# Scan rounds of a diffusion trunk layer: the last-state product and the inner-kernel products come behind the third projection after the scan's input

## The chip, the cores and the metric

The kernel runs on all 8 cores of one Trainium2 chip. Every core runs the same program on its own 1280 tokens: 1024 context tokens (four of the 32 prompt sequences) and 256 latent tokens. The metric is the device time of the slowest core, in microseconds (us). A core has five engines with a queue each: TensorE (PE, matmuls), VectorE (DVE), ScalarE (ACT), GpSimd (POOL) and SyncE (SP, which issues DMAs here). Each works through its instructions in program order and waits on semaphores.

## The reference

One layer with shared weights is applied to context and latent tokens. Cut to what this case touches:

```python
proj = xm @ p['w_in']                     # u | q | k | v | gate_ssm | gate_attn
y_ssm, h_re, h_im = ssm_branch(u, p, h0_re, h0_im)

def ssm_branch(u, p, h0_re, h0_im):
    ug = uf.reshape(bsz, T, SSM_GROUPS, SSM_CH)          # 64 groups x 16 channels
    y = uf * p['ssm_d']
    for d in range(2):                                   # forward, backward
        lam_bar, b_bar = ssm_discretize(...)
        h = ssm_scan(ug, lam_bar, b_bar, h0[:, d], reverse=(d == 1))
        y = y + jnp.real(jnp.einsum('gcp,btgp->btgc', cmat, h)).reshape(bsz, T, D_SSM)
        finals.append(h[:, -1] if d == 0 else h[:, 0])   # last states, an output
    z = jax.nn.gelu(y)
    ...
```

The state has 64 complex numbers per group. The rest of the layer (attention, gates, output projection, a convolutional FFN) comes in later stages and is not touched.

## The kernel before

The stage of the scans ("mix") takes the 64 groups in 8 blocks of 8 groups (`gc`), each block in two directions: 16 rounds, `r = 2 * gc + d`. A sequence of tokens is cut into pieces of 8 steps; a matrix product carries each piece's input into the state (W), a scan of 160 positions runs over the pieces, and two more kinds of products give the output: M (the inner kernel, what happens within a piece) and PC (from the state at the piece's edge). W, M and PC depend only on the weights and are made in each round for the next one.

Beside the scans TensorE works through a list of 164 `fills`: 132 projections (the q, k, v and gate columns, 16 matmuls of 480, 480 or 320 columns each, line 712) and 32 small conditioning products (`wmod`, 32 matmuls of 2 columns, line 701). A round has 10 or 11 of them (`quota`). The order in which fills and scan products follow each other on TensorE is written out by hand in `pe_mix`; `act_mix`, `dve_mix` and `sp_mix` are the same for the other engines.

TensorE in a round r, before the change:

- three fills, with the output products of the last block between them in even rounds from 2 on (`pe_y`, lines 1020 to 1024, into Gelu on ScalarE);
- `pe_wu(r, 2)`: the third group of input products (line 945), named WU2 below; the first two groups were made at the end of the round before;
- a fill, swap B (`pe_swap`, line 897: it exchanges real and imaginary rows of PBst), a fill, the turn of PBst (line 915), a fill, swap C, a fill, the turn of PBsw, a fill, and `pe_wu(r + 1, 0)` and `(r + 1, 1)`, all for round r+1;
- all but one of the remaining fills, `pe_sel` (line 993), the product of the last states, which reads the finished scan Vd of round r and gives VectorE's `tsel` its input, `pe_m` (line 931, M of round r+1, in two halves), and one more fill.

VectorE in a round r: the products of WU's first two groups with the tables (Wd, line 958, and Vd, line 960), `dve_x(r + 1)` (PBst and PCst, lines 818 to 821), the third group, the difference Wd (line 966), the scan (line 973, in backward rounds lines 976 and 978), T (line 981), Ah (985) and Bh (986), then `dve_sel` (`tsel`, line 1001, and two more small ones), the mask of M for r+1 (line 842, two halves) and the tables of sines and cosines for r+1 (lines 864 to 872).

PSUM has 8 banks. `wring` rotates over banks 0 to 3 and serves only the input products. `ring` rotates over banks 4 to 7 and serves everything else of this stage, in TensorE's program order: fills, swaps, turns, `pe_sel`, `pe_m` and the outputs. `Banks.take` adds the wait for the bank's last holder to be read:

```python
    def take(self, e, name, key):
        i = self.ids[self.n % len(self.ids)]
        self.n += 1
        if i in self.held:
            e.wait_ge(*self.book.at(*self.held[i]))
        self.held[i] = (name, key)
```

ScalarE copies fills out of PSUM (line 735), and swaps and turns (906, 923). GpSimd issues the weight loads, one megabyte each, into four buffers.

Of the kernel before, what the change touches and what calls it, by code (L numbers as in the profile page):

```python
# [49 lines left out]
class Book:  # L50
# [16 lines left out]
    def done(self, name, *keys, by=1):  # L67
        n = self.now[name] = self.now.get(name, 0) + by
        for k in keys:
            self.value[name, k] = n  # L70
        return self.sem(name), by

    def at(self, name, key):
        return self.sem(name), self.value.get((name, key), 1 if self.first else None)
# [32 lines left out]
def emit(nc, value, place):  # L107
# [110 lines left out]
    def weights(nm, b, k):  # L218
        n = int(np.prod(IN_SPECS[nm][2:]))
        return wbuf[windex[nm, b] % NS][:, :n].rearrange("p (k n) -> p k n", k=k)  # L220

    def wsem(nm, b):
        return "w%d" % (windex[nm, b] % NS)
# [26 lines left out]
    def meet(e, p):  # L250
        for who in ("pe", "act", "dve", "sp"):
            e.wait_ge(*at("stage_" + who, p))
# [412 lines left out]
    NR = len(rounds)  # L665
# [3 lines left out]
    def v3g(t):  # L669
        return t.rearrange("p (g n) -> p g n", n=128)  # L670

    def vj(t):
        return t.rearrange("p (g j) -> p g j", j=NJ)

    def quota(r):
        return len(fills) * (r + 1) // NR - len(fills) * r // NR
# [11 lines left out]
    def next_fills(who, n):  # L688
        lo = nfill[who]
        nfill[who] = min(lo + n, len(fills))  # L690
        return fills[lo:nfill[who]]

    def pe_fills(e, n):
        for nm, m, ti in next_fills("pe", n):
            if nm == "wmod":
                ps = ring.take(e, "ev_act", (nm, m, ti))
                e.wait_ge(*at(wsem(nm, m), (nm, m)))
                wv = weights(nm, m, 16)
                for mi in range(2):
                    for k in range(16):  # L700
                        mm = e.matmul(ps[:, mi * 2:mi * 2 + 2], lhsT=wv[:, k, mi * 128:(mi + 1) * 128], rhs=scv[:, k, :],
                                      start=(k == 0), stop=(k == 15))
                mm.then_inc(*done("pe_lin", (nm, m, ti), ("w", nm, m)))
                continue
            t0, n_ = TB[ti]
            b, mi = m // 2, m % 2
            if mi == 0 and ti == 0:
                e.wait_ge(*at(wsem(nm, b), (nm, b)))
            wv = weights(nm, b, 16)
            ps = ring.take(e, "ev_act", (nm, m, ti))  # L710
            for k in range(16):
                mm = e.matmul(ps[:, :n_], lhsT=wv[:, k, mi * 128:(mi + 1) * 128], rhs=xm3[:, k, t0:t0 + n_], start=(k == 0), stop=(k == 15))  # L712
            if mi == 1 and ti == 2:
                mm.then_inc(*done("pe_lin", (nm, m, ti), ("w", nm, b)))
            else:
                mm.then_inc(*done("pe_lin", (nm, m, ti)))
# [41 lines left out]
    def pe_u(e, m):  # L758
        b, mi = m // 2, m % 2
        if mi == 0:  # L760
            e.wait_ge(*at(wsem("wu", b), ("wu", b)))
        wv = weights("wu", b, 16)
        for ti, (t0, n_) in enumerate(TB):
            ps = ring.take(e, "ev_act", ("wu", m, ti))
            for k in range(16):
                if m == 0 and ti == 0:
                    e.wait_ge(*at("xm_dve" if k % 2 == 0 else "xm_act", k))
                mm = e.matmul(ps[:, :n_], lhsT=wv[:, k, mi * 128:(mi + 1) * 128], rhs=xm3[:, k, t0:t0 + n_], start=(k == 0), stop=(k == 15))  # L768
            if mi == 1 and ti == 2:
                mm.then_inc(*done("pe_lin", ("wu", m, ti), ("w", "wu", b)))  # L770
            else:
                mm.then_inc(*done("pe_lin", ("wu", m, ti)))
# [120 lines left out]
    def pe_swap(e, w, src, r):  # L893
        for q in range(2):
            ps = ring.take(e, "ss_act", ("sw" + w, r, q))
            e.wait_ge(*at("ss_dve", ("P" + w, r)))
            e.matmul(ps, lhsT=psw_b, rhs=src[:, q * 512:(q + 1) * 512], start=True, stop=True).then_inc(*done("ss_pe", ("sw" + w, r, q)))
# [11 lines left out]
    def pe_turn(e, w, src, r):  # L909
        for q in range(2):  # L910
            ps = ring.take(e, "ss_act", ("W" + w, r, q))
            if w == "sw":
                e.wait_ge(*at("ss_act", ("swB", r, q)))
            for gi in range(4):
                mm = e.matmul(ps[:, gi * 128:(gi + 1) * 128], lhsT=v3g(src)[:, q * 4 + gi, :], rhs=ident_b, start=True, stop=True)
            mm.then_inc(*done("ss_pe", ("W" + w, r, q)))
# [9 lines left out]
    def pe_m(e, r):  # L926
        for q in range(2):
            ps = ring.take(e, "ss_dve", ("mask", r, q))
            e.wait_ge(*at("ss_dve", ("PC", r)))
            for gi in range(4):  # L930
                mm = e.matmul(ps[:, gi * 128:(gi + 1) * 128], lhsT=v3g(PBst)[:, q * 4 + gi, :], rhs=v3g(PCst[r % 4])[:, q * 4 + gi, :],
                              start=True, stop=True)
            mm.then_inc(*done("ss_pe", ("M", r, q)))


    def pe_wu(e, r, t):
        gc, d = rounds[r]
        lo, hi = TRIO[t]
        if d == 0:
            e.wait_ge(*at("ld_u%d" % gc, "all"))  # L940
        for w, src in (("st", Wst), ("sw", Wsw)):
            ps = wring.take(e, "ss_dve", ("WU" + w, r, t))
            e.wait_ge(*at("ss_act", ("W" + w, r, 0 if hi <= 4 else 1)))
            for gl in range(lo, hi):
                mm = e.matmul(ps[:, (gl - lo) * NJ:(gl - lo + 1) * NJ], lhsT=v3g(src)[:, gl, :], rhs=U3[:, gc * GC + gl, :],
                              start=True, stop=True)
        mm.then_inc(*done("ss_pe", ("WU", r, t)))
# [41 lines left out]
    def pe_sel(e, r):  # L989
        gc, d = rounds[r]  # L990
        ps = ring.take(e, "ss_dve", ("sel", r))
        e.wait_ge(*at("ss_dve", ("scan", r)))
        e.matmul(ps[:, 0:GC * 5], lhsT=psw_f, rhs=vj(Vd)[:, :, SEL[d]], start=True, stop=True).then_inc(*done("ss_pe", ("sel", r)))
# [51 lines left out]
    def pe_mix(e):  # L1045
        pe_u(e, 0)
        pe_u(e, 1)
        meet(e, 0)
        pe_swap(e, "B", PBst, 0)
        pe_u(e, 2)  # L1050
        pe_turn(e, "st", PBst, 0)
        pe_u(e, 3)
        pe_swap(e, "C", PCst[0], 0)
        pe_u(e, 4)
        pe_turn(e, "sw", PBsw, 0)
        pe_u(e, 5)
        pe_m(e, 0)
        pe_wu(e, 0, 0)
        pe_wu(e, 0, 1)
        pe_u(e, 6)  # L1060
        pe_u(e, 7)
        for r in range(NR):
            pe_fills(e, 1)
            if r >= 2 and r % 2 == 0:
                pe_y(e, r // 2 - 1, 0)
                pe_fills(e, 1)
                pe_y(e, r // 2 - 1, 1)
                pe_fills(e, 1)
                pe_y(e, r // 2 - 1, 2)
            else:  # L1070
                pe_fills(e, 2)
            pe_wu(e, r, 2)
            pe_fills(e, 1)
            if r + 1 < NR:
                pe_swap(e, "B", PBst, r + 1)
                pe_fills(e, 1)
                pe_turn(e, "st", PBst, r + 1)
                pe_fills(e, 1)
                pe_swap(e, "C", PCst[(r + 1) % 4], r + 1)
                pe_fills(e, 1)  # L1080
                pe_turn(e, "sw", PBsw, r + 1)
                pe_fills(e, 1)
                pe_wu(e, r + 1, 0)
                pe_wu(e, r + 1, 1)
            else:
                pe_fills(e, 4)
            pe_fills(e, quota(r) - 9)
            pe_sel(e, r)
            if r + 1 < NR:
                pe_m(e, r + 1)  # L1090
            pe_fills(e, 1)
        for t in range(3):
            pe_y(e, NG - 1, t)

# [720 lines left out]
    def pe(e):  # L1815
        pe_start(e)
        arrive(e, "pe", 0)
        pe_mix(e)
        step(e, "pe", 1)
        pe_att(e)  # L1820
        step(e, "pe", 2)
        ring.ids = list(range(8))
        pe_merge(e)
        pe_norm2(e)
        pe_up(e)
        pe_down(e)
        pe_final(e)
# [258 lines left out]
```

## Time and profile before

| | |
|---|---|
| median of 3 runs | 2582.64 us (2565.36 to 2864.64) |
| profiled execution, its own time | 2567.23 us |
| span of the profiled execution (slowest core) | 2565.7 us |
| spans of the 8 cores | 2555.5 to 2565.7 us |
| PE busy | 2193.6 us, 85% of the span |
| DVE busy | 1415.1 us, 55% |
| ACT busy | 713.6 us, 28% |
| chain that ended last | PE 73%, DVE 15%, DMA 5%, issue 4% |

The span is the time from the first to the last instruction of a core; the profiled execution's own time is a little longer. "Busy" is the time in which an engine had an instruction in work. The granted clock is what TensorE was allowed to run at, as a share of the upper level of 2.4 GHz; the lower level is 1.2 GHz. The stage of the scans lies between about 274 and 840 us of the span. Times in rows are counted from the span's start.

### The profile page before, as it was taken

The numbers are of one execution on the slowest core, as the hardware profiler recorded it, in microseconds if no ns is written. First come the engines' busy times: TensorE is split into PE (matmuls) and PEld (weight loads), VectorE is DVE, ScalarE is ACT, GpSimd is POOL, SyncE is SP. The second block draws the span as 40 slices with busy tenths as digits, with TensorE's granted clock in tenths as the row PEclk, the third lists the DMA queues.
The fourth block names the chain that finished last, engine by engine and source line by source line (L and its number), as shares of the span: only waits on it lengthen the run. The fifth ranks groups of instructions, "written<-read, shape, count | busy, mean of one in ns | idle before, by whom it ended". The sixth has DMA issues, their size and how long they took to land.

```text
span 2565.7 us, 39737 instructions; the slowest of 8 cores (2555.5 to 2565.7 us)
## 1 busy us (share of the span) xinstructions
PE 2193.6 (85%) x14474; PEld 1245.0 (49%) x14474; DVE 1415.1 (55%) x2310; ACT 713.6 (28%) x1257; POOL 156.2 (6%) x206
## 2 busy tenths in 40 slices
PE   0226999999999177999996999999999999999994
PEld 0113555555555155455553555555555555555552
DVE  3754488889888277455346555555555554111114
ACT  1213234334433177433115222222222221000001
POOL 0000000000000190000000000000000000000000
PEclk9977999999999599999998999999999999999997
DMA  9994688888889860777961333332333325433334
GB/s 170 219 204 125 151 185 188 179 187 186 181 195 182 202 147 2 193 182 199 256 165 47 66 66 66 56 60 52 64 66 66 66 48 155 98 68 57 63 63 174
DMA packets 112925, 327.17 MB, mean 128 GB/s; under 512 B 20960, under 2 KB 73568, under 8 KB 94944
## 3 DMA queue, kind: packets, MB, share of 16 engines
q0 software_dynamic: 26064, 169.95, 38.4%
q1 hardware_dynamic: 86672, 154.68, 19.2%
q8 instruction: 121, 1.98, 0.3%
q14 instruction: 68, 0.56, 0.1%
HBM read 427.54 MB, written 66.98 MB: 193 GB/s over the span
## 4 chain that ended last, share of the span: by engine, by line
PE 73%; DVE 15%; DMA 5%; issue 4%; ACT 1%; another core or an unknown queue 1%; DVEq 1%; SPq 0%; ACTq 0%
PE psum L1659 29%; PE psum L1742 15%; PE psum L712 10%; PE psum L1451 7%; PE psum L768 3%; PE psum L1472 2%; PE psum L1476 2%; DMA aux<-sg_T 1%; DMA Qq<-qk_T 1%; DMA mmask_f<-mmask 1%; PE psum L1343 1%; DVE x L1797 1%; DVE pre_t L534 1%; DVE x L1624 1%
## 5 line engine op out<-in xcount | busy, mean ns | idle before, releaser
L1659 PE MATMUL psum<-xm,wbuf 128*128 128x512 bf16 (+1 forms) x4128 | 746.0, 344 | 4.7 <-DVE accA L1698 4.7
L1659 PEld LDWEIGHTS psum<-xm,wbuf 128*128 128x128 bf16 x4128 | 404.3, 98 | 346.5 <-issue 7.4
L712 PE MATMUL psum<-xm,wbuf 128*128 128x480 bf16 (+1 forms) x2112 | 408.6, 350 | 2.6 <-ACT stage L735 2.5
L1742 PE MATMUL psum<-act,wd 128*128 128x480 bf16 (+1 forms) x2112 | 380.9, 344 | 0.0
L712 PEld LDWEIGHTS psum<-xm,wbuf 128*128 128x128 bf16 x2112 | 206.1, 99 | 176.7 <-issue 19.3
L1742 PEld LDWEIGHTS psum<-act,wd 128*128 128x128 bf16 x2112 | 206.7, 98 | 174.0
L1547 DVE SCALAR_TENSOR_TENSOR x<-psum,modv,x 128x384 f32<-128x384 f32 (+1 forms) x192 | 75.6, 435 | 348.6 <-PE psum L1742 266.1
L1674 ACT ACTIVATE accB<-psum,convb_f,convw_f 128x1280 f32<-128x1280 f32 x44 | 62.4, 1418 | 310.3 <-PE psum L1659 310.3
L735 ACT ACTIVATE stage<-psum 128x480 f32<-128x480 f32 x132 | 69.3, 525 | 276.1 <-PE psum L712 263.5
L1451 PE MATMUL psum<-msrc,wbuf 128*128 128x480 bf16 (+1 forms) x768 | 138.6, 344 | 2.1 <-DVE msrc L1577 2.1
L1674 ACT ACTIVATE accA<-psum,convb_f,convw_f 128x1280 f32<-128x1280 f32 x44 | 62.4, 1418 | 265.7 <-PE psum L1659 263.6
L1757 ACT ACTIVATE fsq<-x 128x480 bf16<-128x480 f32 (+1 forms) x48 | 26.8, 558 | 352.6 <-DVE x L1547 352.6
L1691 DVE SCALAR_TENSOR_TENSOR edlB<-psum,convw_f,edge_f 128x159 f32<-128x159 f32 x44 | 16.9, 383 | 193.6 <-ACT accB L1674 193.6
L768 PE MATMUL psum<-xm,wbuf 128*128 128x480 bf16 (+1 forms) x384 | 75.9, 356 | 52.9 <-DVE xm L494 48.4
L1451 PEld LDWEIGHTS psum<-msrc,wbuf 128*128 128x128 bf16 x768 | 75.1, 98 | 65.6 <-issue 2.4
L1570 DVE TENSOR_TENSOR stg<-psum,aux 128x480 f32<-128x480 f32 (+1 forms) x96 | 56.5, 600 | 64.5 <-ACT aux L1533 38.4
L1691 DVE SCALAR_TENSOR_TENSOR edlA<-psum,convw_f,edge_f 128x159 f32<-128x159 f32 x44 | 16.8, 383 | 129.7 <-ACT accA L1674 129.7
L768 PEld LDWEIGHTS psum<-xm,wbuf 128*128 128x128 bf16 x384 | 37.9, 99 | 89.8 <-issue 60.3
L1472 PE MATMUL psum<-z2src,wbuf 128*128 128x480 bf16 (+1 forms) x384 | 77.1, 344 | 3.9 <-DVE stg L1570 2.0
L445 PE MATMUL psum<-sq_t,ones_b 128*128 128x320 bf16 x64 | 17.7, 470 | 73.1 <-ACT sq_t L458 73.1
L1476 PE MATMUL psum<-osrc,wbuf 128*128 128x480 bf16 (+1 forms) x384 | 77.1, 344 | 0.0
L1533 ACT ACTIVATE aux<-aux 128x480 f32<-128x480 f32 (+1 forms) x96 | 52.2, 557 | 87.9 <-DMA aux<-sg_T 87.1
(260 smaller groups left out, 2804.8 us busy)
## 6 DMA issues: line engine op xcount, KB each, us to landing
wbuf<-wmod POOLq DMA_DIRECT2D x48, 1024.0 KB, 13.3
wbuf<-wupa POOLq DMA_DIRECT2D x22, 1024.0 KB, 8.0
wbuf<-wupb POOLq DMA_DIRECT2D x22, 1024.0 KB, 8.0
wd<-wdown POOLq DMA_DIRECT2D x32, 704.0 KB, 6.3
sg_T<-stage SPq DMA_DIRECT2D x64, 240.0 KB, 7.5
aux<-sg_T SPq DMA_DIRECT2D x64, 240.0 KB, 3.8
x_t<-xT SPq DMA_DIRECT2D x4, 2560.0 KB, 67.7
x<-xT SPq DMA_DIRECT2D x16, 640.0 KB, 32.3
```

Of the source, the lines that this page charges most:

```text
L712: mm = e.matmul(ps[:, :n_], lhsT=wv[:, k, mi * 128:(mi + 1) * 128], rhs=xm3[:, k, t0:t0 + n_], start=(k == 0), stop=(k == 15))
L735: e.activation(out=stage[i % NSG][:, :n_], in_=ps[:, :n_], func=ACT.Identity).then_inc(*done("ev_act", (nm, m, ti)))
L768: mm = e.matmul(ps[:, :n_], lhsT=wv[:, k, mi * 128:(mi + 1) * 128], rhs=xm3[:, k, t0:t0 + n_], start=(k == 0), stop=(k == 15))
L1451: mm = e.matmul(ps[:, :n], lhsT=wv[:, k, mi * 128:(mi + 1) * 128], rhs=src_k(k)[:, t0:t0 + n], start=(k == 0), stop=(k == Kc - 1))
L1472: mm = e.matmul(psA[:, :n], lhsT=wS[:, k, mi * 128:(mi + 1) * 128], rhs=z2src[:, k, t0:t0 + n], start=(k == 0), stop=(k == 7))
L1476: mm = e.matmul(psB[:, :n], lhsT=wA[:, k, mi * 128:(mi + 1) * 128], rhs=osrc[:, k, t0:t0 + n], start=(k == 0), stop=(k == 7))
L1533: e.activation(out=aux[i % NST][:, :n], in_=aux[i % NST][:, :n], func=ACT.Sigmoid).then_inc(*done("gate", i))
L1547: e.scalar_tensor_tensor(out=part(to), in0=part(ps[:, :n]), scalar=gate[:, m, ci:ci + 1], in1=part(x), op0=ALU.mult, op1=ALU.add).then_inc ...
L1570: e.tensor_tensor(out=stg[(i + w) % NST][:, :n], in0=ring.of("ev_dve", (part, m, ti))[:, :n], in1=aux[(i + w) % NST][:, :n], op=ALU.mult). ...
L1659: mm = e.matmul(psum[:, base + t0:base + t0 + n], lhsT=wv[w][:, k, mi * 128:(mi + 1) * 128], rhs=xm2v[:, k, t0:t0 + n], start=(k == 0), st ...
L1674: e.activation(out=acc[w], in_=psum[:, base:base + NTOK], func=ACT.Identity, scale=convw[:, 1, cm:cm + 1], bias=convb[:, cm:cm + 1]).then_ ...
L1742: mm = e.matmul(banks[ti][:, :n], lhsT=wv[:, k, :], rhs=act3[:, half * 22 + k, t0:t0 + n], start=(half == 0 and k == 0), stop=(half == 1 a ...
```

## The change

Within `pe_mix`, `pe_sel` and `pe_m` move forward. The last-state product of round r now stands in front of swap C, behind the third fill after WU2, and M of round r+1 stands right behind swap C. The fill that used to separate them from the round's end joins the others. In the last round, which makes nothing for a next one, `pe_sel` comes after its fifth fill behind WU2. The other engines' programs are unchanged.

```diff
                 pe_turn(e, "st", PBst, r + 1)
                 pe_fills(e, 1)
+                pe_sel(e, r)
                 pe_swap(e, "C", PCst[(r + 1) % 4], r + 1)
+                pe_m(e, r + 1)
                 pe_fills(e, 1)
                 pe_turn(e, "sw", PBsw, r + 1)
                 pe_fills(e, 1)
@@
                 pe_wu(e, r + 1, 1)
             else:
                 pe_fills(e, 4)
-            pe_fills(e, quota(r) - 9)
-            pe_sel(e, r)
-            if r + 1 < NR:
-                pe_m(e, r + 1)
-            pe_fills(e, 1)
+                pe_sel(e, r)
+            pe_fills(e, quota(r) - 8)
         for t in range(3):
             pe_y(e, NG - 1, t)
```

The order on TensorE in round 4, from swap B on, before the change. `Vd,psw_f` is the last-state product, `PCst,PBst` is M, `ident_b,PBst` and `ident_b,PBsw` are the turns, `xm,wbuf` are projections, `U,Wst` and `U,Wsw` input products:

```order
L897 MATMUL psum<-PBst,psw_b 128x512 x2
L712 MATMUL psum<-xm,wbuf_59 128x480 x16
L915 MATMUL psum<-ident_b,PBst 128x128 x8
L712 MATMUL psum<-xm,wbuf_59 128x480 x16
L897 MATMUL psum<-PCst_110,psw_b 128x512 x2
L712 MATMUL psum<-xm,wbuf_59 128x320 x16
L915 MATMUL psum<-ident_b,PBsw 128x128 x8
L712 MATMUL psum<-xm,wbuf_59 128x480 x16
...
L712 MATMUL psum<-xm,wbuf_59 128x480 x16
L993 MATMUL psum<-Vd,psw_f 128x40
L931 MATMUL psum<-PCst_110,PBst 128x128 x8
L712 MATMUL psum<-xm,wbuf_59 128x320 x16
```

The same stretch of TensorE's order after the change:

```order
L897 MATMUL psum<-PBst,psw_b 128x512 x2
L712 MATMUL psum<-xm,wbuf_59 128x480 x16
L915 MATMUL psum<-ident_b,PBst 128x128 x8
L712 MATMUL psum<-xm,wbuf_59 128x480 x16
L993 MATMUL psum<-Vd,psw_f 128x40
L897 MATMUL psum<-PCst_110,psw_b 128x512 x2
L931 MATMUL psum<-PCst_110,PBst 128x128 x8
L712 MATMUL psum<-xm,wbuf_59 128x320 x16
L915 MATMUL psum<-ident_b,PBsw 128x128 x8
L712 MATMUL psum<-xm,wbuf_59 128x480 x16
```

The last-state product and M moved ahead by four places, to both sides of swap C; the projections keep their sequence.

The waits on TensorE at M, before the change (round 2; `ss_dve` is VectorE's semaphore of the scans, `ss_act` ScalarE's, `ev_act` ScalarE's for projections). The two halves of M are the two pairs of rows of line 931:

```order
L993 MATMUL psum<-Vd,psw_f 128x40 [waits ss_act,ss_dve]
L931 MATMUL psum<-PCst_112,PBst 128x128 [waits ss_act,ss_dve]
L931 MATMUL psum<-PCst_112,PBst 128x128 x3
L931 MATMUL psum<-PCst_112,PBst 128x128 [waits ev_act,ss_dve]
L931 MATMUL psum<-PCst_112,PBst 128x128 x3
```

The waits at the same products after the change:

```order
L993 MATMUL psum<-Vd,psw_f 128x40 [waits ev_act,ss_dve]
L897 MATMUL psum<-PCst_112,psw_b 128x512 [waits ss_act,ss_dve] x2
L931 MATMUL psum<-PCst_112,PBst 128x128 [waits ev_act,ss_dve]
L931 MATMUL psum<-PCst_112,PBst 128x128 x3
L931 MATMUL psum<-PCst_112,PBst 128x128 [waits ss_dve]
L931 MATMUL psum<-PCst_112,PBst 128x128 x3
```

The second half of M had a wait on `ev_act`, for the bank of a projection; now it has only a wait on `ss_dve`, and the bank that it takes is the one that the last-state product took four takes earlier.

## Rows read from the trace of the kernel before

**Rows 1.** Waits in the scan stage, 270 to 850 us: total us, times, longest.

```profile
DVE tsel L1001 <- PE psum L993: 47.3, 13, 8.5
PE psum L897 <- DVE PBst L821: 15.4, 8, 3.4
PE psum L945 <- DVE Wd L958: 10.8, 6, 4.2
PE psum L712 <- ACT stage L735: 2.5, 9, 0.5
PE psum L945 <- DVE Vd L960: 2.3, 8, 0.4
```

**Rows 2.** VectorE's timeline, rounds 0, 1 and 7: start, duration, idle before.

```profile
301.72 0.49 DVE L958 TENSOR_TENSOR Wd<-psum,cosT 128x320 f32<-128x320 f32 x1 [7.16 <-PE psum L945]
...
304.38 3.65 DVE L973 TENSOR_TENSOR_SCAN Vd<-rhoM,h_f,Wd 128x160 f32<-128x160 f32 x8 [0.17 <-DVE Wd L966]
308.13 1.49 DVE L981 TENSOR_TENSOR Wd<-Vd,Wd 128x1280 f32<-128x1280 f32 x1
...
311.14 1.49 DVE L986 TENSOR_TENSOR Bh<-Wd,sinT 128x1280 bf16<-128x1280 f32 x1
321.10 0.22 DVE L1001 TENSOR_TENSOR tsel<-psum,sinT 128x40 f32<-128x40 f32 x1 [8.48 <-PE psum L993]
...
336.86 1.23 DVE L821 TENSOR_TENSOR PBst<-s,s 128x1024 bf16<-128x1024 f32 x1
...
344.45 0.48 DVE L976 TENSOR_TENSOR_SCAN Vd<-rhoM,h_f,Wd 128x128 f32<-128x128 f32 x1 [0.17 <-DVE Wd L966]
...
348.60 1.49 DVE L981 TENSOR_TENSOR Wd<-Vd,Wd 128x1280 f32<-128x1280 f32 x1
...
356.49 0.22 DVE L1001 TENSOR_TENSOR tsel<-psum,sinT 128x40 f32<-128x40 f32 x1 [3.41 <-PE psum L993]
...
598.25 1.48 DVE L986 TENSOR_TENSOR Bh<-Wd,sinT 128x1280 bf16<-128x1280 f32 x1
599.65 0.21 DVE L1001 TENSOR_TENSOR tsel<-psum,sinT 128x40 f32<-128x40 f32 x1
```

**Rows 3.** TensorE's timeline behind three waits of different length.

```profile
338.23 1.01 PE L897 MATMUL psum<-PBst,psw_b 128*128 128x512 bf16 x2 [3.44 <-DVE PBst L821]
...
340.74 5.12 PE L712 MATMUL psum<-xm,wbuf 128*128 128x480 bf16 x16
...
400.68 0.30 PE L945 MATMUL psum<-U,Wst 128*128 128x160 bf16 x2 [2.01 <-DVE Wd L958]
...
401.38 5.09 PE L712 MATMUL psum<-xm,wbuf 128*128 128x480 bf16 x16
...
651.40 0.70 PE L897 MATMUL psum<-PBst,psw_b 128*128 128x512 bf16 x2 [0.99 <-DVE PBst L821]
651.94 3.40 PE L712 MATMUL psum<-xm,wbuf 128*128 128x480 bf16 x16
```

**Rows 4.** The scan stage as one window: busy us by engine, granted clock, DMA.

```profile
270.00:850.00 580.00, 535.00 (x4422) 327.45 (x4420) 480.60 (x620) 217.52 (x539) 29.53 (x56) 0.96 0.85 181
```

**Rows 5.** TensorE's timeline, round 0 and one conditioning product of round 2.

```profile
301.45 3.40 PE L712 MATMUL psum<-xm,wbuf 128*128 128x480 bf16 x16
304.69 0.59 PE L897 MATMUL psum<-PBst,psw_b 128*128 128x512 bf16 x2
...
308.37 0.61 PE L915 MATMUL psum<-ident_b,PBst 128*128 128x128 bf16 x8
308.81 2.34 PE L712 MATMUL psum<-xm,wbuf 128*128 128x320 bf16 x16
...
387.35 0.94 PE L701 MATMUL psum<-scb,wbuf 128*128 128x2 bf16 x32
```

**Rows 6.** TensorE's first work of the next stage.

```profile
854.31 1.01 PE L1267 MATMUL psum<-ident_b,vT 128*128 128x128 bf16 x8 [14.79 <-SPq L248]
```

## The prediction

> **What bounds the kernel now.** I read the waits of the scan stage first, then VectorE's and TensorE's timelines of one round, because the change moves work only inside that stage (about 274 to 840 us of the span), and the rest of the kernel starts when it ends. In the waits [rows 1] two engines wait for each other in turn: VectorE waits 47.3 us in 13 waits for the product of the last states (`tsel` for L993), while TensorE waits 15.4 us for PBst, 10.8 us for Wd and 2.3 us for Vd, 28.5 us together. TensorE's waits for ScalarE are small, the largest row 2.5 us in nine waits; I leave them as they are. VectorE's chain shows why the others belong together [rows 2]. In round 0 its Bh begins at 311.14, and then it stands still for 8.48 us until 321.10. Only after that come the masks, the tables, the first products of the next round and PBst, written from 336.86 to 338.09. TensorE gets to swap B early and waits 3.44 us for that PBst [rows 3]. So the late last-state product starves VectorE, and VectorE's delay comes back to TensorE half a round later.
>
> A wait also costs TensorE some clock. Behind the 3.44 us wait a projection of 16 matmuls takes 5.12 us; behind the 2.01 us wait it takes 5.09 us, while behind a wait of 0.99 us it takes the 3.40 of full clock [rows 3]. The excess is 1.7 us each. Over the stage the granted clock averages 0.96 of the upper of its two levels, with 535.0 us of busy time in 580 [rows 4]; summing the excess of every slow piece in the timeline (eight long ones behind waits of 1.8 us or more, and a few short ones) I get about 13 us.
>
> Work without waits, at full clock: rows of back-to-back matmuls last 0.16 longer than the step to the next start (301.45 to 304.69 is 3.24, the row says 3.40). Taken off the rows, a 480-column projection is 3.24 us, a 320-column one 2.18 and a conditioning product 0.78 to 0.80 [rows 5]. The stage has 88, 44 and 32 of them: 285 + 96 + 25 = 406 us. By the same rule a swap of two matmuls is 0.43 and a group of eight 128-column ones (a turn, or M) 0.45 [rows 5]; a 160-column matmul is a third of the 0.2025 of a 480-column one, so a round's 16 input products are 1.1 and an output's 56 matmuls 3.8. That makes 3.4 us a round for small products and 30 us for outputs: 490 us in all, 30.6 a round. VectorE's own round is longer: from 321.10 to 356.49, less 3.41 of waiting, 32.0 us for a backward round [rows 2]. Neither fills the 35.4 us that a round takes now (566 by 16); what is lost is their mutual waiting. The most that the change can give back is 28.5 + 13 = 42 us, 1.6% of the run.
>
> **What the change does.** It removes no instruction and adds none. In rounds 0 to 14 the last-state product of round r goes ahead of swap C, and the eight M products of round r+1 behind it; both stood about four projections later. No DMA, no ScalarE and no VectorE instruction moves, and TensorE waits for no weight load in this stage.
>
> *Removed: VectorE's wait for the last states.* The product now stands three projections behind the round's third group of input products (WU2). That releases masks and tables several us earlier. PBst is through 17.0 us after `tsel` begins (321.10 to 338.09), so about 28 us behind WU2, and TensorE wants it at 30 or later, one projection behind the next WU2; Wd and Vd come before it. I take the 28.5 us to go entirely. Its low end would be that a fifth stays, in short rounds: 6 us.
>
> *Added: a wait for a PSUM bank. I think that this decides.* Projections, swaps, turns, the last-state product and M take their banks from one ring of four, in program order, and each taker waits until the bank's last holder was read. In the new order the takers are: last states (bank a), swap C twice (b, c), M's first half (d), M's second half: bank a again. Its holder is read by `tsel`, and VectorE does `tsel` only after T, Ah and Bh of the round. Before, the bank of M's second half had held a projection, which ScalarE reads at once.
>
> The price for a forward round, from round 0's rows, where VectorE was waiting for WU2: WU2's last matmul is issued by 301.45 and VectorE starts on it at 301.72 [rows 2, 5]. Bh begins at 311.14; `tsel` can begin 1.40 us after Bh begins (598.25 to 599.65, where it waited for nothing) and takes 0.21 [rows 2]; TensorE resumes some 0.2 later, at 312.95. That is 11.5 us behind WU2. A backward round has the longer scan (344.45 to 348.60, 4.15 us, against 304.38 to 308.13, 3.75), so 11.9. TensorE's way from WU2 to M's second half is swap B 0.43, turn 0.45, last states 0.14 (an estimate: they are the smallest), swap C 0.43, half of M 0.22, so 1.67 us, and three projections. Which three follows from the list of projections over rounds 0 to 14: eight rounds have 480, 480 and 320 columns (8.65 us), three have 480, 480 and a conditioning product (7.28), three have 480, 320 and a conditioning product (6.21), round 1 has 480 and two conditioning products (4.84). What is left to wait is then 1.2 (rounds 0, 2, 8, 10), 1.6 (3, 5, 11, 13), 2.5 (4, 12), 2.9 (7), 3.6 (6, 14), 4.0 (9) and 5.4 (1): 36 us over 15 rounds.
>
> *Added: the last-state product's wait for the scan.* The scan is through at about 308.1, 6.7 us behind WU2, and TensorE is there after 0.88 us and the three projections, 5.7 to 9.5. In round 1 it is about 1.3 us early; that only takes a part out of the 5.4 above. It adds where VectorE itself is late, not waiting for WU2, since then `tsel` is later as well: 2 us, between 0 and 6. What queues behind either wait on TensorE is one projection, the turn of swap B and the next round's input products, and ScalarE behind these; VectorE needs them 11 us later.
>
> *Clock.* Before 13 us. After: seven of the 15 waits are 2.5 us or more, in the class that costs 1.7; eight are 1.2 to 1.6, between the 0.99 that cost nothing and the 2.01 that cost 1.7 [rows 3]. Nearer to 0.99 for most; I let two of the eight cost: 9 x 1.7 = 15. Bounds: 12 (the seven alone) and 15 x 2.0 = 30.
>
> The Trainium skill (Perfetto Trace Analysis, Matmul Optimizations) says that the matmul engine scales its power with utilization, so matmuls should run back to back in batches. The row behind the 0.99 us wait does not show a price for so short a break; by that rule read strictly each of the 15 breaks would cost, which is the second rival below.
>
> *Sum.* -28.5 (PBst, Wd, Vd) + 36 (bank) + 2 (late rounds) - 13 + 15 (clock) = +11 us. Low end: 36 - 28.5 + 0 + (12 - 13) = +6, and 0 if the way to `tsel` is 0.4 us shorter each round. High end: 36 - 28.5 + 6 + (30 - 13) = +30, or +36 if 6 us of the old waits stay. The end of the stage passes on one to one: the next stage's first transposes stand behind the last store, 14.79 us idle after TensorE's last output [rows 6]. The profiled execution took 2567.2 us (span 2565.7 and 1.5 around it), so 2578. The median of the three runs shown is 2582.6, 15 above it, the lowest 2565.4.
>
> **Rivals.**
>
> *The waits just go.* If `tsel` has read its bank before TensorE comes to M's second half, because TensorE's way there is 1 to 4 us longer than I count, no bank wait is left and VectorE's early release does all that it can: 28.5, and 8 of the clock's 13, so 2531. For it: 47.3 us of VectorE's waiting lies ready. Against: 1.67 us and three projections stay below 11.5 in each of the 15 rounds.
>
> *Every break drops the clock.* Slower: the break before M's second half comes back in 15 rounds, each followed by 1.7 to 2 us lost at the lower level, and VectorE's late rounds add 6: +30, so 2597. It decides from the point at which breaks of 1.2 to 1.6 us cost the clock. To pass 2% it would take 21 us more, 1.4 a round; a break ends when VectorE's fixed work is done, so I see nowhere for that to come from.
>
> *Nothing moves in time.* If `tsel` before was late for another reason than the product's place, the release is worth nothing and neither is the bank: 2567. Against: 8.48 us at 311 to 321 while TensorE ran projections.
>
> **How the numbers follow.** The forecast with its bounds has 0.66, the gain 0.13, the slower case 0.15, no movement 0.06. A measurement of this kernel tells about 2%, 51 us, from no change. The gain is 36 us and passes only against a high median of before: half of it. Of the slower case a third could pass with the scatter of the runs. So faster 0.07, same 0.88, slower 0.05. The range holds the forecast's bounds, no movement and the slower case, and leaves out the gain: 2558 to 2604.
>
> **What would show it.** In the changed kernel's waits: a new row of TensorE L931 for VectorE's `tsel`, about 15 times, 36 us; VectorE's wait for L993 gone or under 5 us; TensorE's waits for PBst, Wd and Vd gone; VectorE instead waiting at WU2 (`Wd` for L945) in most rounds, some 50 us; the stage's end some 11 us later. The prediction is wrong if L931 does not wait, if Wd, Vd or PBst still stop TensorE, or if TensorE's granted clock in the stage moves by more than 0.03.

## The result, and the profile after

The changed kernel took 2581.3 us in the median of 20 runs, beside 2569.25 us for the kernel before in 20 runs on the same chip. In some executions of either kernel the cores of a die have a lower granted clock and take longer; ratios here are of the other runs, called undisturbed. The ratio is 1.0037, with a 95% interval of 1.0025 to 1.005: about 10 us slower, far inside the 2% that one measurement of this kernel can tell. The profiled executions, whose own times the forecast was summed against, are 2578.07 and 2567.23 us, +10.8. So the sum of the terms met the profiled difference; but the figure of 2578 stands below the 2582.64 shown for the kernel before, because the median of those three runs lay 13 us above that of twenty.

That the sum came out does not make its parts right, so here is the stage core by core. "Length" is from the last start of the stage before (L768, u projections) to the last start of L1024, TensorE's last output product; "rest" is the core's span after that start.

| core | 0 | 1 | 2 | 3 | 4 | 5 | 6 | 7 | mean |
|---|---|---|---|---|---|---|---|---|---|
| length before | 547.3 | 547.2 | 546.9 | 546.7 | 545.8 | 550.4 | 546.7 | 550.3 | 547.7 |
| length after | 549.6 | 560.6 | 549.2 | 562.8 | 550.5 | 560.2 | 552.2 | 560.6 | 555.7 |

The rest is 1724.4 us before and 1722.4 after in the mean: the end of the stage passes on nearly one to one. But the cores fall into two groups after the change. Against the mean of before, four of them (0, 2, 4, 6) lose 3 us in the stage, the other four 13. Only the second kind sets the time.

The waits of a core of the first kind (core 2), 270 to 850 us; total, times, longest:

```profile
DVE Wd L958 <- PE psum L945: 52.5, 11, 8.7
PE psum L931 <- DVE hfin_t L1003: 30.4, 14, 4.0
...
PE psum L931 <- ACT stage L735: 2.7, 8, 0.4
...
PE psum L993 <- DVE Vd L978: 2.1, 2, 1.1
...
DVE tsel L1001 <- PE psum L993: 1.5, 1, 1.5
```

Against [rows 1], VectorE's 47.3 us for the last states are down to 1.5; it now waits for WU2 (`Wd` for L945). TensorE's rows for PBst, Wd and Vd L960 are gone (15.7, 12.6 and 2.1 us on core 1 before). In their place stands the bank wait of M's second half, 30.4 us in 14 waits. The row names `hfin_t`, the small instruction right behind `tsel`; the bank's wait is for `tsel`, L1001, as the order shows. TensorE's and VectorE's timelines of round 1 on core 3 (start, duration, idle before):

```profile
339.92 0.61 PE L897 MATMUL psum<-PCst,psw_b 128*128 128x512 bf16 x2
340.38 0.38 PE L931 MATMUL psum<-PCst,PBst 128*128 128x128 bf16 x4
344.51 0.59 PE L931 MATMUL psum<-PCst,PBst 128*128 128x128 bf16 x4 [3.75 <-DVE hfin_t L1003]
344.89 6.15 PE L712 MATMUL psum<-xm,wbuf 128*128 128x480 bf16 x16
```

```profile
342.65 1.49 DVE L986 TENSOR_TENSOR Bh<-Wd,sinT 128x1280 bf16<-128x1280 f32 x1
344.05 0.21 DVE L1001 TENSOR_TENSOR tsel<-psum,sinT 128x40 f32<-128x40 f32 x1
```

M's first half goes at 340.38, the second not before `tsel`, at 344.51; `tsel` begins 1.40 us behind Bh, the step that [rows 2] gave. The projection behind the break takes 6.15 us for the 3.40 of full clock [rows 3]; a wait of 1.14 us for the scan stands 4.8 us ahead of this break and may have a share in it. A break of half a microsecond costs nothing (round 2, same core):

```profile
382.79 0.38 PE L931 MATMUL psum<-PCst,PBst 128*128 128x128 bf16 x4 [0.57 <-DVE hfin_t L1003]
383.01 3.40 PE L712 MATMUL psum<-xm,wbuf 128*128 128x480 bf16 x16
```

The waits of a core of the second kind (core 3), same stretch:

```profile
DVE Wd L958 <- PE psum L945: 56.0, 12, 9.0
...
PE psum L931 <- DVE hfin_t L1003: 26.5, 13, 3.7
PE psum L931 <- ACT stage L735: 16.7, 10, 13.7
ACT stage L735 <- DMA kTo<-stage: 14.8, 1, 14.8
```

A single wait of 13.7 us is new, and the forecast does not have it: ScalarE stands 14.8 us for a store that is to free a staging buffer. First the store in the chain that ended last (start, duration), then ScalarE's and TensorE's timelines:

```profile
398.10 25.65 DMA kTo<-stage
```

```profile
423.84 0.44 ACT L735 ACTIVATE stage<-psum 128x320 f32<-128x320 f32 x1 [14.82 <-DMA kTo<-stage]
...
410.21 0.61 PE L897 MATMUL psum<-PCst,psw_b 128*128 128x512 bf16 x2
424.52 1.01 PE L931 MATMUL psum<-PCst,PBst 128*128 128x128 bf16 x8 [13.71 <-ACT stage L735]
```

The projections of k are the only ones with two stores each (to `kTo`, an output, and to `qk_T`). Round 3 has six of their copies, and there are five staging buffers. The sixth copy needs the first one's buffer, whose store took 25.65 us to land, so ScalarE cannot read the projection, and M's first half, which takes that projection's bank, stands at the head of TensorE's queue. In the kernel before the same place is on the edge already (core 2: the chain, the same copy, and the turn of PBsw):

```profile
401.30 12.44 DMA kTo<-stage
...
413.82 0.44 ACT L735 ACTIVATE stage<-psum 128x320 f32<-128x320 f32 x1 [1.98 <-DMA kTo<-stage]
...
414.51 0.87 PE L915 MATMUL psum<-ident_b,PBsw 128*128 128x128 bf16 x8 [0.54 <-ACT stage L735]
```

There the store landed in 12.44 us and ScalarE waited 1.98 us. The first taker of that bank was the turn of PBsw, a conditioning product later, and it waited 0.54 us.

What fills the DMA engines can be read for 395 to 410 us of core 3 after the change (packets, MB, share of the 16 engines' time; q0 carries the weight loads that GpSimd issues, q1 the stores):

```profile
q0 software_dynamic: 280, 2.03, 87.9%
q1 hardware_dynamic: 156, 0.49, 12.9%
```

Three loads of a megabyte went out at 389.58, 391.19 and 391.99 us, 6 us ahead of the first k store. They fill the engines, and the stores get the little that is left.

How long that lasts differs, and the rows for 410 to 414 us show it: core 2 before the change, then core 3 after it.

```profile
q1 hardware_dynamic: 959, 1.47, 100.3%
q0 software_dynamic: 10, 0.02, 3.0%
```

```profile
q0 software_dynamic: 74, 0.58, 92.3%
q1 hardware_dynamic: 85, 0.09, 8.4%
```

Before the change the weight loads' queue has run dry there, and the store lands at 413.74. After it, the fourth load goes out only 18.5 us behind the third (410.48 against 391.99; the same on all eight cores), where it was 22.6 to 22.8 us (413.30 against 390.54 on core 2), and q0 is not empty until just before the store lands. On cores 0, 2, 4 and 6 of the changed kernel q0 does run dry for 0.5 to 2 us between 405 and 410, and their first k store lands after 16.4 to 17.5 us; on cores 1, 3, 5 and 7 it does not, and theirs takes 25.65 to 26.3 us (before the change 10.2 to 14.7 us on all eight). This is read from the traces; no run moved the fourth load alone, and what gives four of the cores their gap is not shown.

### The profile page after: what moved, and what is told of

Its sections match the earlier page's. It is cut to its first block, busy times and chain, and to the rows that moved or that the text cites. A ratio compares the mean times of both kernels' runs of the same rounds, so it can differ in the third digit from the quotient of the medians.

```text
span 2576.5 us, 39737 instructions; the slowest of 8 cores (2557.1 to 2576.5 us)
## 1 busy us (share of the span) xinstructions
PE 2199.7 (85%) x14474; PEld 1250.2 (49%) x14474; DVE 1415.0 (55%) x2310; ACT 713.2 (28%) x1257; POOL 156.2 (6%) x206
## 3 DMA queue, kind: packets, MB, share of 16 engines
q1 hardware_dynamic: 86672, 154.68, 19.1%
q8 instruction: 121, 1.98, 0.3%
## 4 chain that ended last, share of the span: by engine, by line
PE 76%; DVE 13%; issue 4%; DMA 4%; ACT 2%; another core or an unknown queue 1%; DVEq 0%; SPq 0%; ACTq 0%
PE psum L1658 29%; PE psum L1741 15%; PE psum L712 11%; PE psum L1450 7%; PE psum L1471 3%; PE psum L1475 3%; PE psum L768 3%; DMA Qq<-qk_T 1%; DMA kTo<-stage 1%; DMA mmask_f<-mmask 1%; PE psum L1342 1%; DVE x L1796 1%; DVE pre_t L534 1%; PE psum L701 1%
## 5 line engine op out<-in xcount | busy, mean ns | idle before, releaser
L768 PE MATMUL psum<-xm,wbuf 128*128 128x480 bf16 (+1 forms) x384 | 75.7, 355 | 51.8 <-DVE xm L494 47.3
L768 PEld LDWEIGHTS psum<-xm,wbuf 128*128 128x128 bf16 x384 | 37.8, 99 | 88.6 <-issue 59.0
```

## The experiments

Lengths and spans are of each run's profiled execution; ratios are against the kernel before on the same chip, with the 95% interval. Of the products' positions two things were to be told apart first: whether the bank or the place costs, and what the store wait hangs on. The diffs are against the changed kernel.

**The last-state product in the other ring.** It takes its bank from `wring`, so M's second half inherits a projection's bank.

```diff
-        ps = ring.take(e, "ss_dve", ("sel", r))
+        ps = wring.take(e, "ss_dve", ("sel", r))
```

> The changed kernel, but the last-state product takes its PSUM bank from the other ring (banks 0 to 3). Theory A (the bank wait of M's second half eats the gain): TensorE's L931 waits for VectorE fall from 28 us to under 5, some 15 us come back one projection later where the turn of PBsw takes M's bank, and the run is some 20 us faster than the changed kernel if the store wait of round 3 is no longer than there, 0.992 to 0.998 of the kernel before. Theory B (the wait for a k store in round 3, 13 to 15 us on every second core, sets the loss and the bank wait is paid for by the waits that went): less than 8 us from the changed kernel, 1.001 to 1.005 of before. Nothing of the computation is left out.

Measured: 0.9953 (0.9928 to 0.9979). The stage is 540.5 us in the mean, 15 less than with the change alone. Core 1 (no store wait), 270 to 860 us:

```profile
DVE Wd L958 <- PE psum L945: 39.6, 8, 9.5
PE psum L915 <- DVE Mm L842: 12.0, 11, 2.8
...
PE psum L993 <- DVE Vd L978: 5.6, 5, 1.3
```

The row of M's second half is gone: the 30 us were the bank. Two smaller rows come in its place, 12.0 us at the turn of PBsw for `Mm`, because the ring's takers have shifted by one, and 5.6 us for the scan. Its cores without a store wait (1, 3, 5, 7) have stages of 534.6 to 537.6 us against 549.2 to 552.2, 15 less. The Trainium skill (Perfetto Trace Analysis, Matmuls) asks that independent groups of matmuls rotate through different PSUM banks, so that reading one overlaps the next; this run agrees, with 15 us for one take moved to other banks.

**Both products one projection later.** Swap C, a fill, the turn of PBsw, then the last states and M.

```diff
-                pe_sel(e, r)
                 pe_swap(e, "C", PCst[(r + 1) % 4], r + 1)
-                pe_m(e, r + 1)
                 pe_fills(e, 1)
                 pe_turn(e, "sw", PBsw, r + 1)
+                pe_sel(e, r)
+                pe_m(e, r + 1)
                 pe_fills(e, 1)
```

> The last-state product and M stand together one projection later, behind the turn of PBsw, with the one ring. TensorE arrives about when tsel reads, and M's second half takes another bank (a turn's or projection's). Theory A: no long wait at L931, PBst, Wd and Vd waits gone as in the changed kernel, some 36 us faster than before, ratio 0.984 to 0.990. Theory B: the same but for the store wait, which then holds a projection and not M, so 10 to 14 us of it may stay: 0.988 to 0.994. If early products are worth nothing in themselves: 1.00.

Measured: 0.9904 (0.9873 to 0.9935). Of TensorE's waits for `tsel` or `hfin_t` one of 0.8 to 2.2 us is left on most cores, at a projection. Core 3, whose stage is 516.4 us:

```profile
DVE Wd L958 <- PE psum L945: 16.3, 4, 7.2
...
DVE tsel L1001 <- PE psum L993: 5.0, 6, 1.5
PE psum L915 <- ACT stage L735: 4.7, 1, 4.7
```

TensorE and VectorE now wait for each other hardly at all. Cores 1, 2, 5 and 7 have the store wait still, 17 to 20 us, and stages of 528 to 532 us:

```profile
ACT stage L735 <- DMA kTo<-stage: 20.6, 1, 20.6
...
PE psum L915 <- ACT stage L735: 19.6, 2, 19.2
```

It sits at a turn here, not at M: the wait belongs to the ring and the stores, not to M.

**Without the k stores to the output.** This leaves out the rows of k in `kTo`, so one of two stores of each k projection.

```diff
-                if m >= 8:
+                if m >= 10:
```

> The changed kernel without the stores of k to the output cache (12 DMAs of 160 to 240 KB left out, the output new_cache_k is not written). Theory B: the 13 to 15 us wait in round 3 goes, the slowest cores come down to the others, ratio to before 0.997 to 1.000. Theory A alone: the store wait was an accident of the one profiled run and stays out of the time, 1.002 to 1.005.

> The kernel before without the stores of k to the output cache (the output new_cache_k is not written): the control for the last one. The waits for k stores there were 1 to 4 us on five of eight cores. Both theories: 0 to 4 us faster than before, ratio 0.998 to 1.000. If it falls as far as the changed kernel does, the stores cost both alike and Theory B is wrong.

Measured: changed kernel 1.0008 (0.9984 to 1.0032), kernel before 1.0004 (0.997 to 1.0038). The ratios alone would not settle it: the changed kernel's interval overlaps both the forecast range and that of the change itself. The traces do. The mean stages are 555.7 us, as with the stores, and 546.2. On core 1 of the changed one:

```profile
PE psum L931 <- DVE hfin_t L1003: 27.6, 14, 3.7
PE psum L931 <- ACT stage L735: 16.8, 9, 14.2
ACT stage L735 <- DMA qk_T<-stage: 15.5, 1, 15.5
```

The wait stays, on the other store of the same tile: 15.1 to 15.5 us on three of the four slow cores, 7.0 us on the fourth. So my theory of doubled stores is wrong.

**Six staging buffers.** Two of the six are only as wide as the 320-column pieces that use them.

```diff
-    NSG = 5
-    stage = [tile("stage%d" % i, 480) for i in range(NSG)]
+    NSG = 6
+    stage = [tile("stage%d" % i, 320 if i % 3 == 2 else 480) for i in range(NSG)]
```

> The changed kernel with six stage buffers for ScalarE's copies instead of five (buffers 2 and 5 with 320 columns, since they always hold the short projection). Nothing is left out. Theory B (a store wait in round 3 of 13 to 15 us sets the slowest core): the wait for the sixth copy moves to the copy after it, which holds no bank that M needs, and shrinks by the time between the two; the slowest cores come down by 6 to 12 us, 0.999 to 1.001 of before. Theory A (bank wait alone): no difference from the changed kernel, 1.002 to 1.005.

Measured: 1.0053 (1.0017 to 1.0088). In the stage it does what it should. All cores are within 549.4 to 552.4 us, mean 550.3, and on core 7:

```profile
PE psum L931 <- DVE hfin_t L1003: 31.7, 15, 3.7
ACT vT L734 <- DMA kTo<-stage: 6.4, 1, 6.4
PE psum L931 <- ACT stage L735: 2.6, 8, 0.5
```

The bank wait is now 31.7 us, in all 15 rounds, as forecast in number. But the slowest core, at 2576.4 us, gained nothing. The rest of the kernel had become longer, 1727.3 us in the mean and 1734.7 on the worst core. The expectation of 0.999 to 1.001 missed here.

**Small weight loads.** Of each conditioning weight from the 17th block on (`wmod`, one megabyte each) only an eighth is loaded; the conditioning values made from them are thus not the reference's.

```diff
+            if nm == "wmod" and b >= 16:
+                e.dma_start(out=wbuf[i % NS][:, :512], in_=din[nm][b][:, 0:2, :].rearrange("p k n -> p (k n)")).then_inc(
+                    *done("w%d" % (i % NS), (nm, b), by=16))
+                continue
```

> The changed kernel with the loads of conditioning weights in this stage cut to an eighth (2 of 16 blocks; the products run on what stands in the buffer, so the modulation values are wrong). Theory C (round 3's stores are late because three 1 MB weight loads issued within 2.4 us fill the DMA engines): ScalarE's wait for the store falls from 15 us to under 3 us on all cores, and the slowest core is 10 to 15 us faster than the changed kernel, 0.998 to 1.000 of before. If the stores are late for their own small packets: the wait stays over 10 us and the time too.

> The kernel before with the same loads cut to an eighth (the modulation values are wrong): the control. Its store waits are 1 to 9 us and mostly hidden. Theory C: 0 to 4 us faster than before, 0.998 to 1.000.

Measured: the changed kernel 1.0023 (1.0004 to 1.0042), above the 0.998 to 1.000 that was expected; the kernel before gave only two undisturbed runs and so no ratio, 2566.5 and 2573.8 us, with a stage of 546.3 us. In the changed one no core has a wait for a store over 2 us, with five buffers and both stores in place. The two queues in 395 to 410 us of core 7:

```profile
q1 hardware_dynamic: 1862, 3.06, 55.1%
q0 software_dynamic: 240, 0.68, 23.7%
```

With q0 at 23.7% instead of 87.9% the 240 KB stores of k to `kTo` land in 5.0 us in the median instead of 25.6. Cores 2 to 7, with a granted clock of 0.96 or 0.97 in the stage, have stages of 546 to 553 us (0 and 1 had 0.92). So the store wait is crowding by weight loads. The undisturbed runs, 2567.7 to 2592.2 us with a median of 2573.8, lie between the two kernels: part of the slowdown goes with the store wait. The waits of M's second half stay (core 7; this kernel's lines are 4 higher):

```profile
PE psum L935 <- DVE hfin_t L1007: 31.8, 15, 3.8
```

The Trainium skill (DMA: Bandwidth & Descriptors, Queues, rings and completion order) says that each DMA engine goes round the queues that have work, a packet at a time. The trace of the changed kernel agrees. From 407 to 413 us on core 3 both queues have work all the time:

```profile
q0 software_dynamic: 99, 0.79, 96.9%
q1 hardware_dynamic: 93, 0.11, 8.0%
```

They send a packet each in turn, but a packet of a weight load carries 8 KB here and one of the stores' queue 1.2 KB, so the stores get an eighth of the bytes.

**One projection later and six buffers.** The diffs of the two runs above together.

> One projection later as in one_later, with six stage buffers. There the copy's wait for a k store was 18 to 21 us on every second core. Theory B: 6 to 15 us less on the slowest cores, 0.985 to 0.989 of before. If the buffers don't matter: 0.990 as one_later.

Measured: 0.9867 (0.9849 to 0.9885), with 2532.8, 2535.3 and 2539.5 us. Stages are 510.5 to 517.3 us. Here the sixth buffer does pay: with the mutual waits gone, the store wait was what was left on the slow cores (528 to 532).

**The change and its six-buffer form again, side by side.**

> The changed kernel once more, beside the next one on the same chip. Theory B: stage 549 to 550 us on the cores without the store wait in round 3 and 560 to 563 on one core of each pair, ratio to before 1.003 to 1.005. If the store wait was a chance of the first runs: 549 to 550 on all cores.

> The changed kernel with six stage buffers once more, since three of its eight times left open whether its shorter stage shows in the whole time. Theory B: stage 549 to 552 us on all eight cores, slowest core 5 to 10 us below the run of the changed kernel beside it, 0.999 to 1.002 of before. If the slowest core is set later in the kernel: the same stage, and a ratio of 1.003 or more again.

Measured: 1.0014 (0.9991 to 1.0037) and 1.0021 (0.9993 to 1.0049). The change had been expected at 1.003 to 1.005; both intervals hold 1, so these runs alone do not tell either kernel from the one before. Their profiled executions took 2578.7 and 2576.5 us. The mean stage falls from 556.4 to 550.8 us, the mean rest grows from 1721.7 to 1727.5. The extra rest is one wait in the attention stage behind, for the loads of q. Core 2 of the change, and core 3 with six buffers, which is its slowest:

```profile
PE psum L1319 <- DVE psum L1357: 32.3, 1, 32.3
DVE Pq L1241 <- DMA Pq<-qk_T: 18.0, 1, 18.0
```

```profile
PE psum L1318 <- DVE psum L1357: 39.8, 2, 38.7
DVE Pq L1241 <- DMA Pq<-qk_T: 22.5, 1, 22.5
```

With six buffers cores 2 and 3 end the scan stage in the same instant (last start of L1024 840.6 on both) and have rests of 1729.0 and 1734.4 us; cores 0 and 1 end 9 us apart (846.2 and 837.3) and have 1720.7 and 1721.5. The other two pairs, 3.1 and 1.0 us apart, lie between, at 1724 to 1732. With five buffers the store wait hits one core of each pair only and keeps the two apart. Over all fourteen profiles of this case it holds in 56 pairs: the six that end the stage within 1.01 us of each other each have a core with a rest of 1731.6 to 1735.3 us, and none of the 39 that end over 3.5 us apart has one above 1727.7. That is an association, with the wait named; that the cores of a pair slow each other's loads was not tried by itself.

**The last-state product alone.** It moves forward, M stays ahead of the last fill.

```diff
-                pe_m(e, r + 1)
...
-            pe_fills(e, quota(r) - 8)
+            pe_fills(e, quota(r) - 9)
+            if r + 1 < NR:
+                pe_m(e, r + 1)
+            pe_fills(e, 1)
```

> Only the last-state product moves forward; M stays where it was, ahead of the round's last fill. Theory A holds that VectorE needs both, since masks and tables come behind tsel and M: VectorE then waits for M (the row Mm for L931) instead of for the last states, some 5 us or more a round, and the early product waits for the scan in most rounds, some 40 us in all: slower than before by 40 to 80 us, 1.015 to 1.03. If the last states were what VectorE lacked: 0.985 to 0.995.

Measured: 1.0313 (1.0242 to 1.0385), from two undisturbed runs of 2653.0 and 2658.9 us, and the mean stage 628.7 us. On core 0, 270 to 930 us, since its stage ends at 919:

```profile
DVE Mm L842 <- PE psum L931: 169.2, 16, 41.9
...
PE psum L993 <- DVE Vd L978: 21.4, 7, 4.0
PE psum L993 <- DVE Vd L973: 19.4, 6, 3.6
...
PE psum L915 <- DVE hfin_t L1003: 15.7, 7, 2.6
...
PE psum L897 <- DVE PBst L821: 14.5, 8, 3.4
```

VectorE does the mask of M right behind `tsel`, so it only changes which late product it waits for. Without the first wait, of 41.9 us at the stage's start, that is 127.3 us in 15 waits for the 47.3 us of [rows 1]; TensorE has new waits of its own, 40.8 us for the scan and 15.7 us for the bank at the turn of PBsw. The other half, M ahead alone, wasn't tried: VectorE reads M only behind `tsel`, and the last states would come behind takers of M's banks, so each side would wait for the other.

**All three: one projection later, six buffers, the other ring.**

> All three: one projection later, six stage buffers, and the last-state product's bank from the other ring. One projection later already takes the bank wait away, so the other ring should add 0 to 3 us: 0.985 to 0.988 of before. A version that beats both kernels.

Measured: 0.9854 (0.9808 to 0.99), a median of 2536.8 us against 2571.5 before. The mean stage is 514.8 us against 513.3 without the ring's change: the ring adds nothing once the place is right. Core 3:

```profile
DVE Wd L958 <- PE psum L945: 12.6, 4, 7.2
...
DVE tsel L1001 <- PE psum L993: 3.3, 5, 1.5
```

This form and the one with one projection later and six buffers are about 35 us faster than the kernel before, and faster still against the changed one.

## Why the prediction came out as it did

**The base.** The steps gave +11 on the profiled 2567.2 us, and +10.8 was measured. But read against the time shown it said the wrong way: 2578 lies 5 us below 2582.64, and the kernel is slower. The step that failed is the last sentence of the sum. It set the figure beside a median 15 us above the profiled execution, and left that gap as it was. One of those three runs was 2864.64 and one 2565.36, so the middle one was a poor measure; twenty runs give 2569.25. The forecast should have said in words that it was for a slowdown of 0.4%.

**What was right.** The named rows came and went as said: `tsel` waits 1.5 us, the rows of PBst, Wd and Vd L960 are gone, the wait of M's second half is there in 13 to 15 rounds, `Wd` waits 52 to 56 us for WU2 (said: some 50), and the granted clock moved by 0.01. That this wait is a bank, not a place, is shown by the run with the other ring.

**What was mis-sized in the stage.** For a typical core the terms were -28.5 + 36 + 2 - 13 + 15 = +11; the lengths give +3 (cores 0, 2, 4, 6 after against the mean of before). The bank term was 36 us; its rows show 27.6 to 30.4 on these four cores, and 31.7 and 31.8 in the two runs without the store wait. TensorE's way was not at fault: M's second half resumes at 312.63, where the same working gives 301.08 + 11.5 = 312.58. The forecast's 1.2 us for round 0 was counted from step to step, though, and rows of waits begin later. The 0.63 us in the row, 0.24 us that the first half waited for ScalarE, and twice the 0.16 us by which a row outlasts its step, make 1.19. So I had put a new wait measured one way against removed waits measured the other way. In one measure, with 0.16 us for each wait: removed 15.7 + 12.6 + 2.1 + 23 x 0.16 = 34.1 us (core 1 before); added 30.4 + 0.9 + 2.1 + 17 x 0.16 = 36.1 us (core 2 after, 0.9 being one more wait of L931, for Bh, and 2.1 the wait for the scan). The waits thus make +2, not the forecast's +9.5. The clock (busy time by the missing share of the granted clock, summed over short slices of the stage) costs 12.1 to 14.7 us before, 13.8 in the mean, and 16.6 to 19.1 on the four undelayed cores after, 17.5 in the mean: +3.8 where I had +2. These cores also have smaller rows that come and go. All of TensorE's idle rows in the stage are 35.6 us in 36 before (mean of the cores) and 37.2 us in 27 after (mean of the four), +0.2 in one measure. With the clock that is +4.0 for the +2.7 of the lengths; 1.3 us stay without a row.

**What was left out.** "TensorE's waits for ScalarE are small ... I leave them as they are", and "No DMA ... moves". The first read a total of 2.5 us as slack. The copy of round 3's sixth k projection was already waiting 1.98 us for a store, and the change made M the next taker of that projection's bank. A store that had landed in 12.44 us took 25.65 us, on one core of each pair, for 13.7 to 14.4 us of TensorE's time. This carried the stage of those four cores from +3 to +13. On the slowest core the stage's end came 15.5 us later (854.8 against 839.3 us), not 11, and the rest was 4.7 us shorter (1721.7 against 1726.4), which nobody forecast: that the sum came out at +10.8 is luck. That weight loads hold the store back is shown by the run with small ones. That they do it longer after the change because the fourth load comes 4 us sooner behind the third is read from the traces: it too moved, though the forecast had "No DMA".

**The rivals.** "The waits just go" needed TensorE to be 1 to 4 us later; it describes the run with both products one projection later: 2544 to 2552 us, and 2533 with the sixth buffer, where 2531 was worked out. "Every break drops the clock" fell: the break of 0.57 us cost no clock, the one of 3.75 us, with another ahead of it, 2.75 us, and the clock's share of the slowdown is 3.8 us, not 15 to 17. "Nothing moves in time" is out, since every run that moved a product moved the stage.

**Open.** What leaves four cores a gap between the weight loads and the others none. And why removing the store wait alone does not lower the slowest core is narrowed to the loads of q in the next stage when two cores of a pair arrive together, not settled.

## What to carry to other kernels

When a product moves forward between others that share a ring of banks, count the takes from it to the next one that gets its bank, and compare with the time its reader needs: here four takes were too few by 2 us a round, and one projection more turned +0.4% into -1%. Move a product together with whatever its reader does right behind it. Measure waits added and waits removed in the same way, read a small wait for a store as an edge, not as slack, and compare stage lengths core by core, since the slowest core can hide a term of the opposite sign.

## What the runs showed of the hardware

Two DMA queues that both have work send about a packet each in turn, and the bytes go by the size of the packets: 99 against 93 packets with 0.79 and 0.11 MB (changed kernel, core 3, 407 to 413 us), 188 against 186 (core 2, 411 to 421 us), 195 against 184 (kernel before, core 2, 418 to 428 us).

The 240 KB stores to `kTo` that were issued from 395 to 410 us landed in a median of 5.0, 12.4 or 25.6 us, with the weight loads' queue at 23.7%, 90.7% and 87.9% of the DMA engines in those 15 us. The last two differ in whether that queue ran dry before the next load, not in its share. Leaving out one of each k projection's two stores left a 15 us wait on three of four cores.

Two cores of a pair that reached the attention stage within 1.01 us of each other had one with 1731.6 to 1735.3 us still to go, in six of six cases; over 3.5 us apart none had more than 1727.7.
